# A pair of experts on TensorE: from two column tiles of 64 to three of 32, 32 and 64, the middle one taken by either expert

## The chip, the cores and the metric

The kernel runs as one program on one core of one Trainium2 chip. The metric is the device time of one execution in microseconds (us). The engines named below are TensorE (PE: matrix products; its weight loads are shown apart as PEld), VectorE (DVE), ScalarE (ACT), GpSimd (POOL) and SyncE (SP, which issues most DMAs). A line L845 is line 845 of the kernel before, unless a sentence says that the line is of the kernel after.

## The reference

One decoder layer: two attention branches over 256 prompt tokens and 64 sample tokens, then a mixture of experts over all 320 tokens. The change is in the mixture. There are 32 experts in 4 groups; a token goes to the 2 best experts of its best group, so there are 640 rows of work, unevenly spread over the experts.

```
p_grp = softmax(t @ w_grp); g_sel = argmax(p_grp); g_w = max(p_grp)
le_g = (t @ w_exp) of the chosen group
top_v, top_i = top_k(softmax(le_g), 2); top_v = top_v / sum(top_v)
combine[token, expert] = g_w * top_v for the two chosen experts, 0 elsewhere
hid = t @ w_ein[expert]                     # 1024 -> 512, for each expert
act = silu(hid[:, :256]) * hid[:, 256:] * combine
out += act @ w_eout[expert]                 # 256 -> 1024
```

All of it is float32. The weights of one expert are 2 MB for `w_ein` and 1 MB for `w_eout`.

## The kernel before, in words

The attention part and the projections end some 540 us into the span and are not touched. Then come, in this order:

- **Routing (DVE, lines 1533 to 1630).** Router products on PE (L799), the choice of experts on DVE, and a table that gives each of the 640 rows a slot. Slots come in tiles of 128 rows, one tile for a pair of experts: the first expert of a pair (0, 2, 4, ...) owns rows 0 to 63, the second rows 64 to 127 (`CAP = 64`). Of an expert with more than 64 rows, those beyond go to an extra tile of 64 rows at the end; up to ten extra tiles (five extra pairs) are built. In this part each DVE instruction waits for the one before (`link`). The gathers wait for it.
- **Gather (POOL, L1753).** An indirect DMA fetches the 128 rows of a pair from DRAM, three pairs ahead.
- **The pair loop (PE, lines 871 to 878), 16 pairs.** For pair p: `hidden(p)` (L845), `turn_rows(p + 1)` (L834, eight transposes of the next pair's rows), `pair_output(p - 1)` (L865), `turn_act(p)` (L854, two transposes). `hidden` multiplies for each of 8 slices k of the model width: for expert e = 0 and 1, the 64 columns of that expert's rows as the stationary operand and 512 columns of its own weights as the moving one, into partitions 64e to 64e + 63 of a bank. So two products of 128 x 64 by 128 x 512 stand in a row, on the two halves of PE's columns. `pair_output` does the same for 2 halves of the output and 2 slices j. Each float32 product shows as two weight loads and two MATMUL records in the trace, so a `hidden` is 16 products and 32 records, a `pair_output` 8 and 16.
- **Around it.** ACT and DVE copy the transposed rows (L1095, L1637), form silu times gate (L1101, L1641), copy the transposed activations (L1645) and scale the outputs (L1107, L1651); POOL scatters the 128 result rows to DRAM by an indirect DMA (L1760).
- **Weights (SP, lines 376 to 401).** Three buffers. For p from 3 on, the `w_ein` of pair p (4 MB) is issued when `hidden(p - 3)` is done, the `w_eout` (2 MB) when `pair_output(p - 3)` is done.
- **Extra pairs (lines 880 to 889 on PE, and likewise on every engine).** Each engine reads the number of extra tiles into a register and takes the branch of an extra pair only where there are tiles for it. An extra pair loads its two experts' weights, gathers, computes and scatters like the others, with nothing beside it.
- **The end.** When all scatters have landed, POOL releases the loads of `y_rows` (L419), PE turns and adds them (L894), and the residual, the final norm and the store of y follow.

Nothing but the order of the code sets the order on an engine; there is no scheduler.

Of the kernel before, what the change touches and what calls it, by code (L numbers as in the profile page):

```python
# [12 lines left out]
I32 = mybir.dt.int32  # L13
ALU = mybir.AluOpType
# [3 lines left out]
P = 128  # L18
# [42 lines left out]
C_COS = C_ONE + 128  # L61
C_SIN = C_COS + N
C_LT = C_SIN + N
C_E = C_LT + 128
C_HALF = C_E + E
C_ROW = C_HALF + 2
C_TOK = C_ROW + 128
C_ALL = C_TOK + 8
# [10 lines left out]
def build(nc, vec, x_t, pages, w_ada, w_in, w1, cmp_pages, k_pages, v_pages, win, w_br, w_out,  # L79
          w_ein, w_eout, consts, win_state,  # L80
          o_y, o_kt, o_small, o_va, o_vs, o_zero, o_win, scratch, h_rows, y_rows):
    with ExitStack() as ctx:
# [6 lines left out]
        row_in = ctx.enter_context(nc.sbuf_tensor("rows_of_slots_in", [P, ALLP], I32))  # L89
        row_out = ctx.enter_context(nc.sbuf_tensor("rows_of_slots_out", [P, ALLP], I32))  # L90
        extra = ctx.enter_context(nc.sbuf_tensor("extra_tiles", [1, 1 + EXTRA], I32))
        page_row = ctx.enter_context(nc.sbuf_tensor("page_row", [1, NB * PAGES], I32))
        banks = [ctx.enter_context(nc.psum_tensor(f"bank{i}", [P, 512], F32)) for i in range(8)]

# [175 lines left out]
        s_sq2, s_ss2, s_h2 = sem("squares2"), sem("square_sums2"), sem("moe_in_ready")  # L270

        s_lg, s_lc, s_le, s_l8, s_l8e = sem("logits"), sem("logit_diffs"), sem("group_exp"), sem("expert_diffs"), sem("expert_exp")
        s_hit, s_tab, s_rows, s_wt = sem("slot_hits"), sem("slot_tables"), sem("slot_rows_ready"), sem("slot_weights_ready")
        s_yt = sem("out_rows_turned")
        s_m, s_pos, s_flag = sem("chosen"), sem("positions"), sem("extra_tiles_ready")
        s_ht, s_hr = sem("h_rows_turned"), sem("h_rows_ready")
# [152 lines left out]
        def _(te):  # L429
# [404 lines left out]
                    m = te.transpose(banks[k // 4][:, P * (k % 4):P * (k % 4 + 1)], xeS[p % 3][:, P * k:P * (k + 1)], ident)  # L834
                m.then_inc(s_xt, 1)

            def hidden(p, loaded=None):
                te.wait_ge(*(loaded or (s_wi[p % 3], 16 * (p // 3 + 1))))
                te.wait_ge(s_xtA, p + 1)
                te.wait_ge(s_xtD, p + 1)  # L840
                if p >= 2:
                    te.wait_ge(s_ac, p - 1)
                for k in range(KD):
                    for e in range(2):
                        m = mm(banks[2 + p % 2][CAP * e:CAP * (e + 1), :], xeT[p % 2][:, k, CAP * e:CAP * (e + 1)],  # L845
                               wi2[p % 3][:, e, k, :], start=(k == 0), stop=(k == KD - 1))
                m.then_inc(s_hd, 1)

            def turn_act(p):
# [4 lines left out]
                    m = te.transpose(banks[4 + p % 2][:, P * j:P * (j + 1)], actS[:, p % 2, P * j:P * (j + 1)], ident)  # L854
                m.then_inc(s_at, 1)

            def pair_output(p, loaded=None):
                te.wait_ge(*(loaded or (s_wo2[p % 3], 16 * (p // 3 + 1))))
                te.wait_ge(s_atE, p + 1)
                for half in range(2):  # L860
                    if p:
                        te.wait_ge(s_yA if half == 0 else s_yD, p)
                    for j in range(2):
                        for e in range(2):
                            m = mm(banks[6 + half][CAP * e:CAP * (e + 1), :], actT[:, p % 2, j, CAP * e:CAP * (e + 1)],  # L865
                                   wo2[p % 3][:, e, j, 512 * half:512 * (half + 1)], start=(j == 0), stop=(j == 1))
                    m.then_inc(s_od, 1)

            te.wait_ge(s_rows, 1)
            turn_rows(0)  # L870
            for p in range(PAIRS):
                hidden(p)
                if p + 1 < PAIRS:
                    turn_rows(p + 1)
                if p:
                    pair_output(p - 1)
                turn_act(p)
            pair_output(PAIRS - 1)

            te.wait_ge(s_flag, 1)  # L880
            n_extra = te.value_load(extra[0:1, 0:1], min_val=0, max_val=EXTRA)
            for x in range(EXTRA // 2):
                p = PAIRS + x
                with te.If(n_extra > 2 * x):
                    loaded = (x_w[p % 3], 64 * (x // 3 + 1))
                    turn_rows(p)
                    hidden(p, loaded)
                    turn_act(p)
                    pair_output(p, loaded)
            for t in range(4):  # L890
                te.wait_ge(s_yl[t], 32)
                for c in range(KD):
# [241 lines left out]
        def _(ve):  # L1134
# [438 lines left out]
            link(ve.tensor_copy(pos[R], banks[1][R, 0:4 * E].rearrange("p (t e) -> p t e", e=E)))  # L1573
            link(ve.tensor_copy(cnt[R], banks[1][R, 4 * E:5 * E]))

            link(ve.tensor_scalar(more[R], cnt[R], CAP + 0.5, None, ALU.is_ge))
            for n in range(2, N // CAP):
                link(ve.scalar_tensor_tensor(more[R], cnt[R], n * CAP + 0.5, more[R], ALU.is_ge, ALU.add))
            for k in range(2):
                link(ve.memset(ends[k][R, 0:16], 0.0))  # L1580
            link(ve.tensor_copy(ends[0][R, 16:48], more[R]))
# [3 lines left out]
            end = ends[1][R, 16:48]  # L1585

            link(ve.tensor_tensor(far[R], end, more[R], ALU.subtract))
            link(ve.tensor_scalar(far[R], far[R], float(CAP), float(CAP * (E - 1)), ALU.mult, ALU.add))
            link(ve.tensor_tensor(far[R], far[R], cst[R, C_E:C_E + E], ALU.subtract))
            link(ve.tensor_scalar(over[R], pos[R], CAP - 0.5, None, ALU.is_ge))  # L1590
            link(ve.tensor_tensor(over[R], over[R], far[R].unsqueeze(1).to_broadcast([RT, 4, E]), ALU.mult))
            link(ve.tensor_tensor(pos[R], pos[R], cst[R, C_E:C_E + E].unsqueeze(1).to_broadcast([RT, 4, E]), ALU.add))
            link(ve.tensor_tensor(pos[R], pos[R], over[R], ALU.add))
            rowf = at(rt + 224, 2, 4)
            for r, ch in enumerate((first, second)):
# [24 lines left out]
            link(ve.tensor_copy(row_out[:, :], to))  # L1620
            ve.tensor_copy(row_in[:, :], none).then_inc(s_rows, 1)
            ve.tensor_copy(wtab, banks[3][:, ALLP:2 * ALLP]).then_inc(s_wt, 1)

            which, tab = big[0:1].rearrange("p a b c -> p (a b c)"), at(rt + 1500, 16)
            for k in range(EXTRA):
# [157 lines left out]
def constants():  # L1783
    import numpy as np
    c = np.zeros((P, C_ALL), np.float32)
    r = np.arange(P)
    c[:, C_ID:C_ID + P] = np.eye(P)
    tri = np.where(r[None, :] <= r[:, None], 0.0, NEG)
    c[:, C_TRI:C_TRI + P] = tri
    c[:, C_TRI + 256:C_TRI + 384] = tri  # L1790
    b2, g, q = r // 64, (r % 64) // 32, r % 8
    c[:, C_R:C_R + P] = (b2[:, None] == b2) & (g[:, None] == g) & (q[:, None] == q)
    for i in range(4):
        tok = np.arange(NS)
        ok = (tok[None, :] // NQ == (2 * i + b2)[:, None]) & (tok[None, :] % NQ <= q[:, None])
        c[:, C_NEW + NS * i:C_NEW + NS * (i + 1)] = np.where(ok, 0.0, NEG)
    c[:, C_WIN:C_WIN + 8] = np.where(np.arange(8)[None, :] >= q[:, None], 0.0, NEG)
    for t in range(2):
        ok = (np.arange(NCMPP) * 16 + 31)[None, :] <= (r + P * t)[:, None]
        c[:, C_CADD + NCMPP * t:C_CADD + NCMPP * (t + 1)] = np.where(ok, 0.0, NEG)  # L1800
        c[:, C_C01 + NCMPP * t:C_C01 + NCMPP * (t + 1)] = ok
    c[:, C_IDX:C_IDX + 16] = np.arange(1, 17)
    c[:, C_ONE:C_ONE + P] = 1.0
    pos = np.concatenate([np.arange(NP_), np.tile(1024 + np.arange(NQ), NB)]).astype(np.float32)
    inv = np.float32(10000.0) ** (-np.arange(32, dtype=np.float32) / np.float32(32))
    ang = (inv[r % 32][:, None] * pos[None, :]).astype(np.float32)
    c[:, C_COS:C_COS + N] = np.cos(ang)
    c[:, C_SIN:C_SIN + N] = np.sin(ang) * np.where(r % 64 < 32, -1.0, 1.0)[:, None]
    c[:, C_LT:C_LT + P] = r[:, None] < r[None, :]
    c[:, C_E:C_E + E] = CAP * np.arange(E)  # L1810
    c[:, C_ROW:C_ROW + P] = r[None, :]
    c[:, C_TOK:C_TOK + 8] = 1 + r[:, None] + RT * np.arange(8)[None, :]
    c[:, C_HALF:C_HALF + 2] = (r // 64)[:, None] == np.arange(2)[None, :]
    return c
# [101 lines left out]
```

## Time and profile before

| | us |
|---|---|
| median of 3 runs (lowest, highest) | 922.28 (920.47, 923.59) |
| the profiled execution, its own time | 921.98 |
| its span in the trace | 920.2 |
| mean granted clock of PE, as a share | 0.906 |
| PE busy / DVE busy / ACT busy / POOL busy | 766.7 / 259.9 / 163.4 / 81.5 |

The profiled execution's own time is 1.8 us over its span, and 0.3 us under the median of the runs. Busy time is the union of an engine's instructions. PE is busy for 83% of the span, but a MATMUL record's end is modelled, and records of different column tiles lie over each other, so the starts are what is read below.

### The profile page before, as it was taken

The numbers are of one execution on the slowest core, as the hardware profiler recorded it, in microseconds if no ns is written. First come the engines' busy times: TensorE is split into PE (matmuls) and PEld (weight loads), VectorE is DVE, ScalarE is ACT, GpSimd is POOL, SyncE is SP. The second block draws the span as 40 slices with busy tenths as digits, with TensorE's granted clock in tenths as the row PEclk, the third lists the DMA queues.
The fourth block names the chain that finished last, engine by engine and source line by source line (L and its number), as shares of the span: only waits on it lengthen the run. The fifth ranks groups of instructions, "written<-read, shape, count | busy, mean of one in ns | idle before, by whom it ended". The sixth has DMA issues, their size and how long they took to land.

```text
span 920.2 us, 10780 instructions
## 1 busy us (share of the span) xinstructions
PE 766.7 (83%) x3964; PEld 426.6 (46%) x3964; DVE 259.9 (28%) x792; ACT 163.4 (18%) x401; POOL 81.5 (9%) x119
## 2 busy tenths in 40 slices
PE   2999999999999775987789986389987987876585
PEld 2636665555666542443456655233322322322184
DVE  0223332011000886555512235611111011111005
ACT  2013432111001662222200021011111010110002
POOL 0000000032000342000000000111101001001000
PEclk9999999999999898978899996579999989998756
DMA  9968678252440675799998432148999999986041
GB/s 358 395 212 296 239 274 295 118 226 92 183 183 0 219 286 191 266 346 388 351 411 382 183 132 77 33 174 332 425 422 423 423 423 423 424 334 259 13 104 57
DMA packets 51369, 238.57 MB, mean 259 GB/s; under 512 B 8930, under 2 KB 17122, under 8 KB 39090
## 3 DMA queue, kind: packets, MB, share of 16 engines
q1 hardware_dynamic: 42834, 223.93, 62.2%
q0 software_dynamic: 6176, 11.83, 3.7%
q10 hardware_dynamic: 2304, 2.10, 0.7%
q8 instruction: 33, 0.54, 0.2%
q14 instruction: 22, 0.18, 0.1%
HBM read 236.43 MB, written 18.09 MB: 277 GB/s over the span
## 4 chain that ended last, share of the span: by engine, by line
PE 67%; DMA 19%; DVE 7%; issue 3%; SPq 1%; ACT 1%; POOL 0%; POOLq 0%; DVEq 0%; ACTq 0%
PE bank L484 15%; DMA arena<-in_w_ein 15%; PE bank L845 8%; PE bank L457 6%; PE bank L778 4%; PE bank L787 4%; PE bank L865 4%; PE bank L894 3%; PE bank L440 2%; PE bank L527 2%; DMA arena<-in_w_br 2%; PE bank L681 2%; PE bank L492 1%; DMA arena<-in_w 1%; PE bank L834 1%
## 5 line engine op out<-in xcount | busy, mean ns | idle before, releaser
L845 PE MATMUL bank<-arena 128*64 128x512 f32 x544 | 138.1, 666 | 33.1 <-DMA arena<-in_w_ein 31.3
L484 PE MATMUL bank<-arena 128*128 128x320 f32 x512 | 141.7, 433 | 0.0
L484 PEld LDWEIGHTS bank<-arena 128*128 128x128 f32 x512 | 95.7, 189 | 45.3 <-issue 6.4
L845 PEld LDWEIGHTS bank<-arena 128*64 128x64 f32 x544 | 42.1, 152 | 118.1 <-issue 84.5
L865 PE MATMUL bank<-arena 128*64 128x512 f32 x272 | 62.1, 598 | 1.4 <-issue 1.4
L1637 DVE COPY arena<-bank 128x512 f32<-128x512 f32 x17 | 11.8, 692 | 162.3 <-PE bank L834 162.3
L457 PE MATMUL bank<-arena 128*128 128x512 f32 x128 | 56.8, 594 | 0.0
L1101 ACT ACTIVATE arena<-bank 128x256 f32<-128x256 f32 x17 | 6.5, 385 | 180.0 <-PE bank L845 180.0
L1760 POOL DMA_INDIRECT y_rows<-arena,rows_of_slots_out x17 | 17.1, 1004 | 231.7 <-DVE arena L1651 231.7
L778 PE MATMUL bank<-arena 128*128 128x320 f32 x128 | 36.5, 447 | 1.3 <-DMA arena<-in_w_br 1.3
L457 PEld LDWEIGHTS bank<-arena 128*128 128x128 f32 x128 | 23.4, 187 | 28.5 <-issue 27.5
L787 PE MATMUL bank<-arena 128*128 128x320 f32 x128 | 34.8, 432 | 1.5 <-DVE arena L1489 1.5
L894 PE MATMUL bank<-arena 80*128 80x80 f32 x128 | 27.6, 422 | 10.1 <-DMA arena<-y_rows 10.1
L704 PE MATMUL bank<-arena 128*128 128x128 f32 x80 | 17.3, 385 | 21.4 <-ACT arena L1040 13.7
L865 PEld LDWEIGHTS bank<-arena 128*64 128x64 f32 x272 | 18.5, 136 | 33.5 <-issue 33.5
L957 ACT ACTIVATE arena<-bank 32x320 f32<-32x320 f32 x60 | 25.7, 428 | 41.5 <-PE bank L484 41.0
L894 PEld LDWEIGHTS bank<-arena 80*128 80x128 f32 x128 | 27.4, 333 | 11.0 <-DMA arena<-y_rows 11.0
L778 PEld LDWEIGHTS bank<-arena 128*128 128x128 f32 x128 | 25.0, 196 | 12.4 <-ACT arena L1056 1.4
L834 PE MATMUL bank<-arena 128*128 128x128 f32 x136 | 20.3, 297 | 12.0 <-DMA arena<-h_rows,rows_of_slots_in 12.0
L787 PEld LDWEIGHTS bank<-arena 128*128 128x128 f32 x128 | 24.1, 189 | 12.2 <-DVE arena L1489 2.0
L834 PEld LDWEIGHTS bank<-arena 128*128 128x128 f32 x136 | 16.0, 151 | 25.2 <-issue 18.2
L492 PE MATMUL bank<-arena 128*128 128x1 f32 x64 | 13.8, 352 | 16.2 <-DMA arena<-in_w 16.2
(312 smaller groups left out, 888.9 us busy)
## 6 DMA issues: line engine op xcount, KB each, us to landing
arena<-in_w_ein SPq DMA_DIRECT2D x16, 4096.0 KB, 34.2
arena<-in_w_eout SPq DMA_DIRECT2D x16, 2048.0 KB, 24.8
arena<-in_w_ada SPq DMA_DIRECT2D x12, 2048.0 KB, 9.3
arena<-in_w_in SPq DMA_DIRECT2D x10, 2048.0 KB, 9.9
arena<-in_k_pages SPq DMA_DIRECT2D x64, 320.0 KB, 6.3
arena<-in_v_pages SPq DMA_DIRECT2D x64, 320.0 KB, 9.8
arena<-in_cmp_pages SPq DMA_DIRECT2D x48, 128.0 KB, 9.2
arena<-in_win SPq DMA_DIRECT2D x16, 256.0 KB, 5.0
```

The source lines that it names most:

```text
L440: m = mm(banks[6][32 * j:32 * (j + 1), :], condS[:, k + j, :], ring[q][:, k + j, :], start=(k == 0), stop=(k == 4))
L457: m = mm(banks[2 * v + part][:, :].rearrange("p (j n) -> p j n", n=16), w1_sb[v][:, 8 * part + t, :], xc[:, :, c:c + 16], start=(t == 0), ...
L484: m = mm(banks[c % 4][:, 0:N], ring[q][:, k, P * (c % 4):P * (c % 4 + 1)], hT[:, k, :], start=(k == 0), stop=(k == KD - 1))
L492: m = mm(banks[7][:, v:v + 1], w1_sb[v][:, t, :], pe[:, v, t:t + 1], start=(t == 0), stop=(t == 15))
L527: m = mm(bank[0:tn, 0:width], hT[:, k, t0:t0 + tn], ring[q][:, k, 0:width], start=(k == 0), stop=(k == KD - 1))
L778: m = mm(banks[2 * (c % 2) + a][:, 0:N], wbr_sb[:, 4 * a + k, P * c:P * (c + 1)], src[:, k, :], start=(k == 0), stop=(k == 3))
L787: m = mm(banks[4 + c % 2][:, 0:N], wo_sb[:, k, P * c:P * (c + 1)], mT[:, k, :], start=(k == 0), stop=(k == KD - 1))
L834: m = te.transpose(banks[k // 4][:, P * (k % 4):P * (k % 4 + 1)], xeS[p % 3][:, P * k:P * (k + 1)], ident)
L845: m = mm(banks[2 + p % 2][CAP * e:CAP * (e + 1), :], xeT[p % 2][:, k, CAP * e:CAP * (e + 1)], wi2[p % 3][:, e, k, :], start=(k == 0), stop ...
L865: m = mm(banks[6 + half][CAP * e:CAP * (e + 1), :], actT[:, p % 2, j, CAP * e:CAP * (e + 1)], wo2[p % 3][:, e, j, 512 * half:512 * (half + ...
L894: m = mm(banks[c][:, RT * t:RT * (t + 1)], yR[0:RT, t, r, P * c:P * (c + 1)], ident[0:RT, 0:RT], start=(r == 0), stop=(r == 1))
L957: act(qr[32 * r:32 * (r + 1), c % 3, :], banks[c % 4][32 * (r ^ 1):32 * (r ^ 1) + 32, 0:N], ACT.Copy)
```

## The change

A pair's 128 rows become three column tiles: rows 0 to 31 (the "middle", which belongs to either expert), rows 32 to 63 (always the first expert) and rows 64 to 127 (always the second). Where the first expert has at most 32 rows, the register `mid` is 1, and the tile 0 to 31 is multiplied with the second expert's weights, which so has room for 96 rows; otherwise `mid` is 0 and both have 64. PE reads `mid` for each of the 16 pairs from a small table, and the address of the moving operand of the first tile is formed from it. The routing on DVE works with the new capacities (`room`), and an extra tile is needed only for rows beyond them. For the extra pairs the tiles are the two of 64 as before. The number of DMAs and of instructions on ACT, POOL and SP is unchanged.

```diff
@@ constants of the routing and two small tables @@
 C_COS = C_ONE + 128
 C_SIN = C_COS + N
 C_LT = C_SIN + N
-C_E = C_LT + 128
-C_HALF = C_E + E
+C_WRAP = C_LT + 128
+C_PUT = C_WRAP + E
+C_OWN = C_PUT + E
+C_HALF = C_OWN + E
...
+        whole_i = ctx.enter_context(nc.sbuf_tensor("whole_tiles", [RT, E], I32))
+        middle = ctx.enter_context(nc.sbuf_tensor("middle_tiles", [1, PAIRS], I32))
...
-            def hidden(p, loaded=None):
+            def tiles_of(p):
+
+                if p >= PAIRS:
+                    return [(CAP * e, CAP, lambda w, e=e: w[:, e]) for e in range(2)]
+                mid = te.value_load(middle[0:1, p:p + 1], min_val=0, max_val=1)
+                return [(0, 32, lambda w: w[:, bass.ds(mid, 1)].rearrange("p e k n -> p (e k) n")),
+                        (32, 32, lambda w: w[:, 0]), (CAP, CAP, lambda w: w[:, 1])]
+
+            def hidden(p, tiles, loaded=None):
                 te.wait_ge(*(loaded or (s_wi[p % 3], 16 * (p // 3 + 1))))
                 te.wait_ge(s_xtA, p + 1)
                 te.wait_ge(s_xtD, p + 1)
                 if p >= 2:
                     te.wait_ge(s_ac, p - 1)
                 for k in range(KD):
-                    for e in range(2):
-                        m = mm(banks[2 + p % 2][CAP * e:CAP * (e + 1), :], xeT[p % 2][:, k, CAP * e:CAP * (e + 1)],
-                               wi2[p % 3][:, e, k, :], start=(k == 0), stop=(k == KD - 1))
+                    for r, n, of in tiles:
+                        m = mm(banks[2 + p % 2][r:r + n, :], xeT[p % 2][:, k, r:r + n], of(wi2[p % 3])[:, k, :],
+                               start=(k == 0), stop=(k == KD - 1))
                 m.then_inc(s_hd, 1)
...
-            def pair_output(p, loaded=None):
+            def pair_output(p, tiles, loaded=None):
                 te.wait_ge(*(loaded or (s_wo2[p % 3], 16 * (p // 3 + 1))))
                 te.wait_ge(s_atE, p + 1)
                 for half in range(2):
                     if p:
                         te.wait_ge(s_yA if half == 0 else s_yD, p)
                     for j in range(2):
-                        for e in range(2):
-                            m = mm(banks[6 + half][CAP * e:CAP * (e + 1), :], actT[:, p % 2, j, CAP * e:CAP * (e + 1)],
-                                   wo2[p % 3][:, e, j, 512 * half:512 * (half + 1)], start=(j == 0), stop=(j == 1))
+                        for r, n, of in tiles:
+                            m = mm(banks[6 + half][r:r + n, :], actT[:, p % 2, j, r:r + n],
+                                   of(wo2[p % 3])[:, j, 512 * half:512 * (half + 1)], start=(j == 0), stop=(j == 1))
                     m.then_inc(s_od, 1)
 
             te.wait_ge(s_rows, 1)
             turn_rows(0)
+            te.wait_ge(s_mid, 1)
+            tiles = [tiles_of(0)]
             for p in range(PAIRS):
-                hidden(p)
+                hidden(p, tiles[p])
                 if p + 1 < PAIRS:
                     turn_rows(p + 1)
+                    tiles.append(tiles_of(p + 1))
                 if p:
-                    pair_output(p - 1)
+                    pair_output(p - 1, tiles[p - 1])
                 turn_act(p)
-            pair_output(PAIRS - 1)
+            pair_output(PAIRS - 1, tiles[PAIRS - 1])
 
...
-                    hidden(p, loaded)
+                    hidden(p, tiles_of(p), loaded)
                     turn_act(p)
-                    pair_output(p, loaded)
+                    pair_output(p, tiles_of(p), loaded)
             for t in range(4):
...
-            link(ve.tensor_scalar(more[R], cnt[R], CAP + 0.5, None, ALU.is_ge))
-            for n in range(2, N // CAP):
-                link(ve.scalar_tensor_tensor(more[R], cnt[R], n * CAP + 0.5, more[R], ALU.is_ge, ALU.add))
+            room, fits = at(rt + 1620, PAIRS, 2), at(rt + 1652, PAIRS)
+            link(ve.tensor_scalar(fits[R], cnt[R, 0:E:2], 32.5, None, ALU.is_le))
+            ve.tensor_scalar(room[R, :, 0], fits[R], -32.0, float(CAP), ALU.mult, ALU.add)
+            link(ve.tensor_scalar(room[R, :, 1], fits[R], 32.0, float(CAP), ALU.mult, ALU.add))
+            room = room.rearrange("p i e -> p (i e)")
+            wholei = whole_i[:, :]
+            link(ve.tensor_tensor(more[R], cnt[R], room[R], ALU.subtract))
+            link(ve.tensor_scalar(wholei, more[R], 0.0, CAP - 1.0, ALU.max, ALU.add))
+            link(ve.tensor_scalar(wholei, wholei, 6, None, ALU.logical_shift_right))
+            link(ve.tensor_copy(more[R], wholei))
             for k in range(2):
                 link(ve.memset(ends[k][R, 0:16], 0.0))
             link(ve.tensor_copy(ends[0][R, 16:48], more[R]))
@@ -1585,11 +1607,22 @@
             end = ends[1][R, 16:48]
 
             link(ve.tensor_tensor(far[R], end, more[R], ALU.subtract))
-            link(ve.tensor_scalar(far[R], far[R], float(CAP), float(CAP * (E - 1)), ALU.mult, ALU.add))
-            link(ve.tensor_tensor(far[R], far[R], cst[R, C_E:C_E + E], ALU.subtract))
-            link(ve.tensor_scalar(over[R], pos[R], CAP - 0.5, None, ALU.is_ge))
-            link(ve.tensor_tensor(over[R], over[R], far[R].unsqueeze(1).to_broadcast([RT, 4, E]), ALU.mult))
-            link(ve.tensor_tensor(pos[R], pos[R], cst[R, C_E:C_E + E].unsqueeze(1).to_broadcast([RT, 4, E]), ALU.add))
+            link(ve.tensor_scalar(far[R], far[R], float(CAP), float(CAP * E), ALU.mult, ALU.add))
+            link(ve.tensor_tensor(far[R], far[R], room[R], ALU.subtract))
+            link(ve.tensor_tensor(far[R], far[R], cst[R, C_PUT:C_PUT + E], ALU.subtract))
+            link(ve.tensor_tensor(far[R], far[R], cst[R, C_WRAP:C_WRAP + E], ALU.add))
+            every = [RT, 4, E]
+
+            def wide3(ap):
+                return ap.unsqueeze(1).to_broadcast(every)
+
+            mid4 = at(rt + 1668, 4, E)
+            ve.scalar_tensor_tensor(over[R], pos[R], 0.5, wide3(room[R]), ALU.add, ALU.is_ge)
+            link(ve.scalar_tensor_tensor(mid4[R], pos[R], 0.5, wide3(cst[R, C_OWN:C_OWN + E]), ALU.add, ALU.is_ge))
+            ve.tensor_tensor(over[R], over[R], wide3(far[R]), ALU.mult)
+            link(ve.tensor_tensor(mid4[R], mid4[R], wide3(cst[R, C_WRAP:C_WRAP + E]), ALU.mult))
+            link(ve.tensor_tensor(pos[R], pos[R], wide3(cst[R, C_PUT:C_PUT + E]), ALU.add))
+            link(ve.tensor_tensor(pos[R], pos[R], mid4[R], ALU.subtract))
             link(ve.tensor_tensor(pos[R], pos[R], over[R], ALU.add))
...
+            ve.tensor_copy(middle[:, :], fits[0:1]).then_inc(s_mid, 1)
...
-    c[:, C_E:C_E + E] = CAP * np.arange(E)
+    first = np.arange(E) % 2 == 0
+    c[:, C_OWN:C_OWN + E] = np.where(first, 32, CAP)
+    c[:, C_PUT:C_PUT + E] = P * (np.arange(E) // 2) + np.where(first, 32, CAP)
+    c[:, C_WRAP:C_WRAP + E] = np.where(first, 64, 128)
```

On PE, the place is one turn of the pair loop. Before, a `hidden`, `turn_rows`, `pair_output` and `turn_act`:

```order
289 L845 MATMUL bank<-arena 64x512 x16
290 L834 MATMUL bank<-arena 128x128 x8
291 L865 MATMUL bank<-arena 64x512 x8
292 L854 MATMUL bank<-arena 128x128 x2
293 L845 MATMUL bank<-arena 64x512 x16
```

The same place after, from `turn_rows` on (L838, L877, L866 and L857 are the new lines of `turn_rows`, `pair_output`, `turn_act` and `hidden`; ISA is an operation on PE's registers, 64x512 a product into 64 partitions):

```order
372 L838 MATMUL bank<-arena 128x128 x8
373 L845 TENSOR_LOAD middle_tiles
374 L845 ISA x2
375 L877 ISA
376 L877 MATMUL bank<-arena 32x512 x2
377 L877 MATMUL bank<-arena 64x512
...
387 L866 MATMUL bank<-arena 128x128 x2
388 L857 ISA
389 L857 MATMUL bank<-arena 32x512 x2
390 L857 MATMUL bank<-arena 64x512
391 L857 ISA
392 L857 MATMUL bank<-arena 32x512 x2
```

Where a row of 16 products of one shape stood, the shape now alternates: two products into 32 partitions and one into 64, 8 times in `hidden` and 4 times in `pair_output`, each time behind one register operation. Once for a pair there is the load of the table's entry with two more.

On DVE, the place is the slot table of the routing, behind the copy of the counts. Before:

```order
577 L1574 COPY arena<-bank 80x32
578 L1576 TENSOR_SCALAR arena<-arena 80x32
579 L1578 SCALAR_TENSOR_TENSOR arena<-arena 80x32 x3
...
583 L1587 TENSOR_TENSOR arena<-arena 80x32
584 L1588 TENSOR_SCALAR arena<-arena 80x32
585 L1589 TENSOR_TENSOR arena<-arena 80x32
586 L1590 TENSOR_SCALAR arena<-arena 80x128
587 L1591 TENSOR_TENSOR arena<-arena 80x128
588 L1592 TENSOR_TENSOR arena<-arena 80x128
589 L1593 TENSOR_TENSOR arena<-arena 80x128
```

And after (the rows that are left out are the same in both):

```order
577 L1589 COPY arena<-bank 80x32
578 L1592 TENSOR_SCALAR arena<-arena 80x16
579 L1593 TENSOR_SCALAR arena<-arena 80x16
580 L1594 TENSOR_SCALAR arena<-arena 80x16
...
588 L1609 TENSOR_TENSOR arena<-arena 80x32
589 L1610 TENSOR_SCALAR arena<-arena 80x32
590 L1611 TENSOR_TENSOR arena<-arena 80x32
591 L1612 TENSOR_TENSOR arena<-arena 80x32
592 L1613 TENSOR_TENSOR arena<-arena 80x32
593 L1620 SCALAR_TENSOR_TENSOR arena<-arena 80x128
```

Between the counts and the slots stand 20 instructions of a small shape (80x16 or 80x32) where there were 15, and 7 of 80x128 where there were 4.

## Rows read from the trace of the kernel before

**Rows 1.** The page, costliest groups: busy us, mean ns, idle before it
```profile
L845 PE MATMUL bank<-arena 128*64 128x512 f32 x544 | 138.1, 666 | 33.1 <-DMA arena<-in_w_ein 31.3
```
**Rows 2.** Busy us (instructions) in three stretches: PE, PEld, DVE, ACT, POOL; PEclk, DMA, GB/s
```profile
630.00:660.00 30.00, 30.00 (x150) 11.02 (x148) 5.23 (x10) 4.33 (x8) 4.40 (x5) 1.00 1.01 423
700.00:750.00 50.00, 40.19 (x176) 13.98 (x174) 6.31 (x12) 5.01 (x9) 6.07 (x6) 0.90 1.01 423
872.00:905.00 33.00, 28.03 (x130) 27.84 (x131) 5.53 (x20) 2.82 (x6) 0.12 (x1) 0.50 0.34 80
```
**Rows 3.** Timeline of PE, first pairs: start, us, engine, line, operation, xcount, idle before
```profile
602.49 9.47 PE L845 MATMUL bank<-arena 128*64 128x512 f32 x32 [0.87 <-DVE arena L1637]
611.89 1.09 PE L834 MATMUL bank<-arena 128*128 128x128 f32 x8
614.62 7.09 PE L845 MATMUL bank<-arena 128*64 128x512 f32 x32
621.64 1.09 PE L834 MATMUL bank<-arena 128*128 128x128 f32 x8
622.66 3.65 PE L865 MATMUL bank<-arena 128*64 128x512 f32 x16
626.25 0.44 PE L854 MATMUL bank<-arena 128*128 128x128 f32 x2
633.63 1.09 PE L834 MATMUL bank<-arena 128*128 128x128 f32 x8
```
**Rows 4.** Timeline of the stage's end, PE and DVE
```profile
834.42 3.60 PE L865 MATMUL bank<-arena 128*64 128x512 f32 x16
...
839.26 3.65 PE L865 MATMUL bank<-arena 128*64 128x512 f32 x16 [0.87 <-issue]
...
842.95 0.75 DVE L1651 TENSOR_SCALAR arena<-bank,arena 128x512 f32<-128x512 f32 x1 [3.79 <-PE bank L865]
...
866.91 0.75 DVE L1651 TENSOR_SCALAR arena<-bank,arena 128x512 f32<-128x512 f32 x1 [3.79 <-PE bank L865]
```
**Rows 5.** Timeline of PE where shapes of 32, 64 and 128 columns meet
```profile
36.31 1.92 PE L440 MATMUL bank<-arena 128*32 128x512 f32 x16
...
352.06 1.93 PE L681 MATMUL bank<-arena 128*32 128x512 f32 x16
353.92 1.08 PE L686 MATMUL bank<-arena 128*64 128x512 f32 x4
354.94 1.93 PE L681 MATMUL bank<-arena 128*32 128x512 f32 x16
```
**Rows 6.** Timeline of weight loads (PEld) at the change from L681 to L686
```profile
352.95 0.13 PEld L681 LDWEIGHTS bank<-arena 128*32 128x32 f32 x4 [0.30 <-issue]
353.92 0.20 PEld L686 LDWEIGHTS bank<-arena 128*64 128x64 f32 x4 [0.84 <-issue]
```
**Rows 7.** Timeline of PE where only half of the columns were in use
```profile
176.66 0.64 PE L541 MATMUL bank<-arena 128*64 128x512 f32 x1
176.67 0.69 PE L544 MATMUL bank<-arena 128*64 128x280 f32 x2
...
399.28 0.85 PE L707 MATMUL bank<-arena 128*64 128x128 f32 x3
400.06 0.35 PE L665 MATMUL bank<-arena 128*32 128x64 f32 x4
```
**Rows 8.** Line 881 on PE's sequencer: duration min/median/max in ns, first and last start
```profile
L881 PEldq TENSOR_LOAD <-extra_tiles x1: 490/490/490, 839.3 to 839.3; - x1
L881 PEldq FUSED_REGOPS  x1: 170/170/170, 839.9 to 839.9; - x1
```
**Rows 9.** Timeline of DVE in the slot table
```profile
579.77 1.62 DVE L1576 TENSOR_SCALAR arena<-arena 80x32 f32<-80x32 f32 x1
581.42 0.63 DVE L1578 SCALAR_TENSOR_TENSOR arena<-arena 80x32 f32<-80x32 f32 x3
...
584.93 0.29 DVE L1592 TENSOR_TENSOR arena<-arena 80x128 f32<-80x128 f32 x1
585.25 0.29 DVE L1593 TENSOR_TENSOR arena<-arena 80x128 f32<-80x128 f32 x1
```

More of the change, by code:

```diff
@@ L272, in build @@
         s_lg, s_lc, s_le, s_l8, s_l8e = sem("logits"), sem("logit_diffs"), sem("group_exp"), sem("expert_diffs"), sem("expert_exp")
-        s_hit, s_tab, s_rows, s_wt = sem("slot_hits"), sem("slot_tables"), sem("slot_rows_ready"), sem("slot_weights_ready")
+        s_mid, s_hit, s_tab, s_rows, s_wt = sem("middle_tiles_ready"), sem("slot_hits"), sem("slot_tables"), sem("slot_rows_ready"), sem("slot_weights_ready")
         s_yt = sem("out_rows_turned")
```

## The prediction

> **What bounds the kernel now.** I read the page first, then busy time and DMA by stretch, then the timeline of the pair loop and of its end, and last the places elsewhere in the program where PE changes the width of its column tiles, because the change makes PE do that all the time.
>
> The costliest group is `hidden`, and its idle time is a wait for `w_ein` [rows 1]. The stretches say the same: from 630 to 660 us PE has no gap, from 700 to 750 it is busy for 40 of 50 us, and in both the DMA moves 423 GB/s with all its engines busy [rows 2]. 6.29 MB for a pair at 423 GB/s are 14.9 us. PE without a wait needs 11.99 us for a pair: from one `turn_rows` to the next, 621.64 to 633.63 [rows 3]. So only the first four pairs run at PE's speed, off buffers that were filled before; the others run at DMA's speed. If PE never waited, the fifteenth pair's last step (the DVE scaling L1651) would come at 621.64 + 14 x 11.99 + 8.53 = 798.0, the 8.53 being the two `pair_output`s at the end, 834.42 to 842.95 [rows 4]. It comes at 842.95. So 45.0 us of the stage is what waiting for DMA costs (the page puts 31.3 of it down as waits [rows 1]; most of the rest is the lower clock after them, 0.90 against 1.00 [rows 2]). That is PE's slack: 45.0 / 16 = 2.8 us for a pair.
>
> Behind the sixteen pairs one extra pair runs, since the costliest group counts 544 = 17 x 32 records [rows 1]. The same L1651 ends it at 866.91, 23.96 us later [rows 4]. From there to the span's end at 920.2 are 53.3 us of scatter, reload, turning and norm, which the change leaves alone.
>
> **The change part by part.**
>
> *The extra pair.* Working the routing out from the reference's inputs gives one expert above 64 rows: number 27 with 67. It is the second of its pair, and the first, number 26, has 13. So `mid` is 1 there, 27 has room for 96, and no other expert has over 44. The extra pair goes on every engine, with its 6 MB: -24.0 us. Its cover is nothing, it stands alone, so all of that is gained.
>
> *Routing on DVE.* Five small linked instructions more (20 for 15) at 0.21 (0.63 for three) and three of 80x128 more at 0.32 (584.93 to 585.25) [rows 9]: 5 x 0.21 + 3 x 0.32 = 2.0 us. The gathers and `hidden(0)` wait for this chain, and no weights are fetched meanwhile (the fourth pair's are issued when `hidden(0)` ends), so it counts in full: +2.0. The 1.62 us of L1576 [rows 9] is eight times what its like takes; I take it to reappear in the instruction that takes its place; if it goes or doubles, that is 1.4 us either way. The table `middle` is one more small copy behind the row numbers, and stands beside the gathers: nothing.
>
> *Registers on PE.* Per pair a load of the table (0.49 us), register work (0.17) and 12 register operations, for which 0.17 is the nearest row [rows 8]: 2.7 us on the sequencer. The load of line 881 stands at 839.3, when the `pair_output` issued before it has just begun (839.26) and runs to 842.9 [rows 4, 8]: PE's sequencer is ahead of its array. With a k-step that is longer than the issue of its instructions, I take nothing. If none is covered it is 2.7 x 16 = 43 us.
>
> *Three column tiles.* This decides. Call the products of one slice (k in `hidden`, half and j in `pair_output`) a step; a pair has 8 + 4 = 12. Before, a step is two products on the two halves of the columns, beside each other: 7.02 us for 8 steps (614.62 to 621.64), 0.88 each; 3.59 for the 4 of `pair_output` (622.66 to 626.25) [rows 3]. A group of records on all tiles so comes every 0.44 us, and a step has two groups. The trace has no step of mixed widths. The nearest rows:
> - Four tiles of 32 columns run beside each other: 16 records, four groups, in 1.92 us with the last one's end [rows 5]. Equal tiles of 32 are no problem.
> - Where the width changes it costs: L681 (32 wide, four groups) takes 1.86 us until L686 (64 wide) starts, and L686's two groups take 1.02 until L681 starts again [rows 5], against 1.76 and 0.88 at 0.44 a group. And the weights of the new width are not loaded ahead: PEld stands idle for 0.84 us in front of L686, while within L681 the next weights are in 0.30 us after the last ones [rows 6].
> - That could be because the new tiles lie on columns that are still in use. Two places speak on it. Tiles of one width on different columns run free of each other: of L541 and L544, 64 wide, the second starts two records while the first has one going [rows 7]. L707 then uses columns 0 to 63 alone, three records in a row; L665 has four tiles of 32, two of them on columns 64 to 127, where nothing runs. None of its records starts before 400.06, when the third record of L707, at 0.21 us each behind 399.28, has ended (399.92), and its first four start together [rows 7]. Free columns did not help: PE seems to empty itself before it takes another width.
>
> So in a step after, the two tiles of 32 run beside each other, then the array empties, then the tile of 64 runs alone, then it empties again. By the rows: two groups of L681 with the change behind them, 1.86 - 2 x 0.43 = 1.00 us, and L686's 1.02: 2.02 us for a step. Bounds: below, 0.88, if the three run beside each other; 1.76 if they do not, but the change of width were free. Above, 2.08, if the widths change four times in a step (4 x 0.52, half of L686's 1.02 being 0.51). I take 2.02, since it is read from these same widths and 512 moving columns.
>
> The Trainium skill has this as a rule (TensorEngine Tiling (Array Packing), Key Properties): changing the tiling mode, not just the tile, drains TensorE, while tiles of one mode run in parallel. By it the step is the 2.02 of the rows. The trace agrees as far as L707 and L665 go [rows 7].
>
> `hidden` becomes 8 x 2.02 = 16.16 (+9.14), `pair_output` 8.08 (+4.49), a pair 11.99 + 13.63 = 25.62 us. That is over the 14.9 of DMA: PE is the bound, the DMA waits for buffers, its waits on PE go, and the clock stays at 1.00 as from 630 to 660 [rows 2].
>
> *The sum*, in us of the span. `hidden(0)` starts at 602.49 + 2.0 = 604.5. The next `turn_rows` follows after 9.40 + 9.14 (623.0), the one after it 9.75 + 9.14 later (641.9) [rows 3]. To the last `turn_rows` are 13 x 25.62 (975.0), to the end of `hidden(15)` one more (1000.6), and the last two `pair_output`s take 8.53 + 2 x 4.49 [rows 4]: L1651 at 1018.1 instead of 842.95. The tail of 53.3 makes a span of 1071.4, and 1.8 beside the span 1073. Against the profiled 921.98 (the median is 922.28, the same within 0.3): -45.0 of DMA waits, -24.0, +2.0, +16 x 13.63 = +218.
>
> **The rivals.**
> - *The three tiles run beside each other* (faster). For it: L686 and L681 share all their columns, so the cost there could be theirs alone; L665's two free tiles are issued behind two that were blocked. Against: tiles of one width do pass each other (L544), those of L665 did not. The step is then 0.88, with all register work uncovered a pair is 11.99 + 2.7 = 14.7, still under 14.9, and the time is 921.98 - 24.0 + 2.0 = 900. The point from which it turns: slack and gain together, 45.0 + 24.0 - 2.0 = 67 us over 192 steps, is 0.35 us. Up to a step of 1.23 us the kernel is faster, above it slower.
> - *The issue of PE's instructions shows.* Register operations stand between all steps; uncovered they bring 1073 + 43 = 1116. Against it: the load at 839.3 under running products [rows 8].
> - *The clock falls.* In the turning of the outputs PE is busy for 28 of 33 us and still has a granted clock of 0.50, the lower level of 1.2 GHz [rows 2]. Were the stage to get that, each pair would take twice its 25.6: 1073 + 16 x 25.6 = 1480. Against it: products 512 columns long ran at 1.00, also where widths change (L681's groups take 0.44, as those of the pair loop).
> - *The change doesn't do what it says:* the extra pair stays, because the counts on the chip differ. Then 24.0 us come back, 1097 with mixed tiles at 2.02.
>
> The Trainium skill speaks for the first rival too (TensorE: Matmul & The Clock Gate, Part 3): three column tiles of 32 with 512 columns gave 2.38 times the rate of one, and weight loads are pulled ahead where the row groups don't conflict. Its three tiles are of one width, which the rows of L440 show here as well; on mixed widths it says nothing.
>
> **How the numbers follow.** The mixed step near 2.02 us, with its bounds 1.76 (192 x 0.26 = 50 less, 1023) and uncovered registers (1116): 0.82, with the extra pair's return in it. Tiles beside each other, near 900: 0.14. The low clock: 0.02. Something between, 0.02. The range 1020 to 1120 holds the first case whole, and that is 8 in 10. A measurement of this kernel tells a difference of 0.3%, some 3 us, from none. Faster 0.14; within it 0.01, since that needs a step within 0.02 us of 1.23; slower 0.85.
>
> **What would show it.** In the changed profile, per step: two records of 128*64 alone, then two groups of 128*32, `hidden` 16 us long, `turn_rows` every 25.6 us, PE without a wait for `w_ein`, the DMA under 260 GB/s in the loop. In `hidden`, 16 x 16 MATMUL records of 128*64, and no gather after the sixteenth, show the extra pair gone. `hidden(0)` some 2 us later shows the routing. Wrong: a `hidden` of 7 us with DMA waits as before, or records of 128*64 that start within 0.02 us of those of 128*32.

## The result and the profile after

| | before | after |
|---|---|---|
| median of 4 runs, us (lowest, highest) | 922.93 (920.47, 924.48) | 1066.21 (1066.06, 1068.65) |
| profiled execution, its own time / span | 921.98 / 920.2 | 1066.09 / 1064.2 |
| PE busy | 766.7 | 949.5 |
| data moved by DMA, MB | 238.57 | 232.38 |

The ratio of the times is 1.156, with a 95% interval of 1.153 to 1.159: slower by 143 us. The forecast was 1073, in a range of 1020 to 1120.

The costliest group of the page, to be read against [rows 1], whose DMA wait of 31.3 us is gone:

```profile
L857 PE MATMUL bank<-arena 128*32 (+2 forms) x768 | 257.3, 613 | 1.0 <-DVE arena L1672 1.0
```

It has 768 = 16 x 48 records: 16 pairs, no extra one. Kept apart by form, the three tiles of a step read as follows (PE, from 600 us to 1012 us; same columns). The form with no shape behind it is the one whose address comes from the register:

```profile
L857 PE MATMUL bank<-arena 128*64 128x512 f32 x256 | 138.1, 621 | 0.0
L857 PE MATMUL bank<-arena 128*32 x256 | 135.0, 609 | 1.0 <-DVE arena L1672 1.0
L857 PE MATMUL bank<-arena 128*32 128x512 f32 x256 | 135.0, 609 | 0.0
```

Each form alone covers 135 to 138 us, and all three together 257: about two of them end to end, not one (all beside each other) and not three. The ends of records are modelled and reach into the next ones, so the sum is not exact. The timeline of PE shows the same by starts, to be compared with [rows 3] (L838 is `turn_rows`, L857 `hidden`, L877 `pair_output`, L866 `turn_act`; a merged row carries the shape of its first record):

```profile
601.14 1.94 PE L838 MATMUL bank<-arena 128*128 128x128 f32 x8 [5.80 <-DMA arena<-h_rows,rows_of_slots_in]
604.07 17.98 PE L857 MATMUL bank<-arena 128*32 x48 [0.99 <-DVE arena L1672]
621.98 1.09 PE L838 MATMUL bank<-arena 128*128 128x128 f32 x8
624.34 0.44 PE L866 MATMUL bank<-arena 128*128 128x128 f32 x2 [1.27 <-ACT arena L1110]
624.71 15.95 PE L857 MATMUL bank<-arena 128*32 x48
640.59 1.09 PE L838 MATMUL bank<-arena 128*128 128x128 f32 x8
641.62 8.01 PE L877 MATMUL bank<-arena 128*32 x24
649.56 0.44 PE L866 MATMUL bank<-arena 128*128 128x128 f32 x2
649.93 15.95 PE L857 MATMUL bank<-arena 128*32 x48
665.81 1.09 PE L838 MATMUL bank<-arena 128*128 128x128 f32 x8
```

From 624.71 to 640.59 are 15.88 us for 8 steps: 1.985 us a step, where it was 0.88. From one `turn_rows` to the next, 640.59 to 665.81, are 25.22 us, where it was 11.99. The weight loads (PEld) tell why:

```profile
625.69 0.19 PEld L857 LDWEIGHTS bank<-arena 128*64 128x64 f32 x2 [0.84 <-issue]
626.70 0.14 PEld L857 LDWEIGHTS bank<-arena 128*32 128x32 f32 x4 [0.81 <-issue]
627.68 0.19 PEld L857 LDWEIGHTS bank<-arena 128*64 128x64 f32 x2 [0.84 <-issue]
```

The loader stands idle for 0.84 and 0.81 us, as it did for 0.84 in front of L686 [rows 6], and now twice in every step: the two groups of 32 start at 624.71 and 625.16, and the first weights of the other width come at 625.69, about when the second group has ended. Since ends are modelled in the trace, that the end is waited for rests on the experiments below. The tile of 64 then has 1.01 us for itself (625.69 to 626.70), the two of 32 share 0.98. Busy time in two stretches of the stage (columns as in [rows 2]) shows the bound turned round, PE without a gap at a clock of 1.00, and a third of the DMA idle:

```profile
700.00:750.00 50.00, 50.00 (x165) 10.16 (x164) 4.20 (x8) 3.34 (x6) 4.04 (x4) 1.00 0.65 262
800.00:900.00 100.00, 100.00 (x326) 20.18 (x327) 8.40 (x16) 6.68 (x12) 8.08 (x8) 1.00 0.67 266
```

### The profile page after: what moved, and what is told of

It reads as the page before. It is cut to its first block, busy times and chain, and to the rows that moved or that the text cites. A ratio compares the mean times of both kernels' runs of the same rounds, so it can differ in the third digit from the quotient of the medians.

```text
span 1064.2 us, 11640 instructions
## 1 busy us (share of the span) xinstructions
PE 949.5 (89%) x4290; PEld 429.1 (40%) x4290; DVE 259.0 (24%) x797; ACT 161.7 (15%) x398; POOL 79.5 (7%) x117
## 2 busy tenths in 40 slices
DMA packets 50509, 232.38 MB, mean 218 GB/s; under 512 B 8578, under 2 KB 16770, under 8 KB 38610
## 3 DMA queue, kind: packets, MB, share of 16 engines
q1 hardware_dynamic: 42258, 217.67, 53.2%
## 4 chain that ended last, share of the span: by engine, by line
PE 85%; DVE 6%; DMA 4%; issue 2%; SPq 1%; ACT 1%; POOL 0%; POOLq 0%; DVEq 0%; ACTq 0%
PE bank L857 24%; PE bank L488 13%; PE bank L877 12%; PE bank L461 5%; PE bank L782 3%; PE bank L791 3%; PE bank L909 3%; PE bank L444 2%; PE bank L531 2%; DMA arena<-in_w_br 2%; PE bank L838 2%; PE bank L685 1%; PE bank L496 1%; DMA arena<-in_w 1%; PE bank L619 1%
## 5 line engine op out<-in xcount | busy, mean ns | idle before, releaser
L857 PE MATMUL bank<-arena 128*32 (+2 forms) x768 | 257.3, 613 | 1.0 <-DVE arena L1672 1.0
L877 PE MATMUL bank<-arena 128*32 (+2 forms) x384 | 128.2, 609 | 1.0 <-issue 1.0
L857 PEld LDWEIGHTS bank<-arena 128*32 128x32 f32 (+1 forms) x768 | 43.1, 117 | 203.9 <-issue 203.9
L488 PEld LDWEIGHTS bank<-arena 128*128 128x128 f32 x512 | 95.7, 189 | 45.3 <-issue 6.4
L877 PEld LDWEIGHTS bank<-arena 128*32 128x32 f32 (+1 forms) x384 | 21.5, 117 | 96.9 <-issue 96.9
L1686 DVE TENSOR_SCALAR arena<-bank,arena 128x512 f32<-128x512 f32 x16 | 12.0, 751 | 112.3 <-PE bank L877 112.3
L708 PE MATMUL bank<-arena 128*128 128x128 f32 x80 | 17.4, 388 | 21.2 <-ACT arena L1055 13.5
L461 PEld LDWEIGHTS bank<-arena 128*128 128x128 f32 x128 | 23.4, 188 | 28.5 <-issue 28.3
L782 PEld LDWEIGHTS bank<-arena 128*128 128x128 f32 x128 | 25.0, 196 | 12.6 <-ACT arena L1071 1.6
L791 PEld LDWEIGHTS bank<-arena 128*128 128x128 f32 x128 | 24.1, 189 | 12.2 <-DVE arena L1504 2.0
L838 PE MATMUL bank<-arena 128*128 128x128 f32 x128 | 18.3, 288 | 5.8 <-DMA arena<-h_rows,rows_of_slots_in 5.8
```

Of the source, the lines that this page charges most:

```text
L461: m = mm(banks[2 * v + part][:, :].rearrange("p (j n) -> p j n", n=16), w1_sb[v][:, 8 * part + t, :], xc[:, :, c:c + 16], start=(t == 0), ...
L488: m = mm(banks[c % 4][:, 0:N], ring[q][:, k, P * (c % 4):P * (c % 4 + 1)], hT[:, k, :], start=(k == 0), stop=(k == KD - 1))
L782: m = mm(banks[2 * (c % 2) + a][:, 0:N], wbr_sb[:, 4 * a + k, P * c:P * (c + 1)], src[:, k, :], start=(k == 0), stop=(k == 3))
L791: m = mm(banks[4 + c % 2][:, 0:N], wo_sb[:, k, P * c:P * (c + 1)], mT[:, k, :], start=(k == 0), stop=(k == KD - 1))
L857: m = mm(banks[2 + p % 2][r:r + n, :], xeT[p % 2][:, k, r:r + n], of(wi2[p % 3])[:, k, :], start=(k == 0), stop=(k == KD - 1))
L877: m = mm(banks[6 + half][r:r + n, :], actT[:, p % 2, j, r:r + n], of(wo2[p % 3])[:, j, 512 * half:512 * (half + 1)], start=(j == 0), stop= ...
```

## The experiments

Theory A is that of the prediction: tiles of one width run beside each other; before PE takes a tile of another width, all tiles must have ended, whatever columns they use. Against it stood B, the registers make PE slow; C, a step with more than two products is too much; D, only tiles that share columns wait. The edits are to the changed kernel.

**Four tiles of 32.** The tile of 64 is cut into two. The result is that of the changed kernel.

```diff
                 return [(0, 32, lambda w: w[:, bass.ds(mid, 1)].rearrange("p e k n -> p (e k) n")),
-                        (32, 32, lambda w: w[:, 0]), (CAP, CAP, lambda w: w[:, 1])]
+                        (32, 32, lambda w: w[:, 0]), (64, 32, lambda w: w[:, 1]), (96, 32, lambda w: w[:, 1])]
```

> The tile of 64 columns is cut into two of 32, so a step has four equal tiles of 32; registers, routing and result stay as in the changed kernel. Theory A (the array empties at each change of width): no change of width is left inside hidden or pair_output, the four run beside each other, a step is 0.86 to 0.88 us, a pair 12.0 us on PE, so DMA is the bound again: 922 - 24 + 1.6 = 900 us. Rival B (the register-formed address or the register operations between the steps make PE slow): nothing changes, 1066 us. Rival C (PE takes only two products beside each other, the third waits): a step of four is two groups of two, 1.7 us or more, 1010 us or more.

Measured: 899.36 us (897.71 to 903.35, 4 runs), against 921.92 of the kernel before on the same chip; ratio 0.977, interval 0.973 to 0.982. It beats both kernels. PE's timeline:

```profile
616.39 7.07 PE L857 MATMUL bank<-arena 128*32 x64
623.40 1.09 PE L838 MATMUL bank<-arena 128*128 128x128 f32 x8
624.42 3.64 PE L877 MATMUL bank<-arena 128*32 x32
627.99 0.44 PE L866 MATMUL bank<-arena 128*128 128x128 f32 x2
628.36 7.07 PE L857 MATMUL bank<-arena 128*32 x64
635.37 1.09 PE L838 MATMUL bank<-arena 128*128 128x128 f32 x8
```

64 records take 7.07 us where 32 took 7.09 before [rows 3], a pair 11.97 us (623.40 to 635.37) against 11.99. So more products, the register-formed address and 12 register operations a pair cost nothing that can be seen. B and C fall. The page's row of `hidden` has the waits for `w_ein` back, which had gone from the changed kernel's, so DMA is the bound again:

```profile
L857 PE MATMUL bank<-arena 128*32 128x512 f32 (+1 forms) x1024 | 127.6, 655 | 31.6 <-DMA arena<-in_w_ein 30.6
```

**Two tiles of 64, with the new routing.** It leaves out the choice of weights for the middle rows.

```diff
-                mid = te.value_load(middle[0:1, p:p + 1], min_val=0, max_val=1)
-                return [(0, 32, lambda w: w[:, bass.ds(mid, 1)].rearrange("p e k n -> p (e k) n")),
-                        (32, 32, lambda w: w[:, 0]), (CAP, CAP, lambda w: w[:, 1])]
+                return [(CAP * e, CAP, lambda w, e=e: w[:, e]) for e in range(2)]
```

> The changed kernel with its new routing, but the two column tiles of 64 of the kernel before for every pair and no register (the middle rows always take the first expert's weights, so this leaves out the choice of weights). It prices the extra pair and the routing alone. All theories: 922 - 24.0 for the extra pair + 1.6 for the routing = 900 us; a step 0.88 us. If the removed extra pair were worth less than its 24 us, the time lies above 900.

Measured: 900.75 us (893.99 to 904.29, 4 runs), ratio 0.975, interval 0.969 to 0.981. The extra pair, less the longer routing, was to be worth 22.4 us; the medians differ by 921.92 - 900.75 = 21.2, and the runs lie 10 us apart, so this is confirmed only within some microseconds. The loss of the changed kernel is in how its tiles run: 1066.21 - 900.75 = 165 us.

**Three tiles, fixed addresses.**

```diff
-                return [(0, 32, lambda w: w[:, bass.ds(mid, 1)].rearrange("p e k n -> p (e k) n")),
-                        (32, 32, lambda w: w[:, 0]), (CAP, CAP, lambda w: w[:, 1])]
+                return [(0, 32, lambda w: w[:, 1]), (32, 32, lambda w: w[:, 0]), (CAP, CAP, lambda w: w[:, 1])]
```

> Three tiles of 32, 32 and 64 as in the changed kernel, but the first always takes the second expert's weights by a fixed address: no load of the table and no register operation (leaves out the choice of weights). Theory A: the widths still alternate, a step stays 1.985 us and the time 1066. Rival B: 900 us. Rival C: 1066.

Measured: 1066.43 us (one run). A step is again 1.985 us (`hidden` starts at 624.64, the next line at 640.52). B falls from this side too.

**Three tiles, sorted by width.**

```diff
-                for k in range(KD):
-                    for r, n, of in tiles:
+                for width in (32, 64):
+                    for k in range(KD):
+                        for r, n, of in tiles:
+                            if n == width:
```

(and likewise around `for j in range(2)` in `pair_output`)

> The changed kernel, but in hidden all 8 slices of the two tiles of 32 come first, then all 8 of the tile of 64, and likewise for the 2 slices of each half in pair_output. Changes of width in a pair fall from 24 to 6. Theory A: tiles of different width never overlap, so 48 groups of records at 0.43 us remain, and only the cost of 18 changes goes, (1.985 - 4 x 0.43) / 2 = 0.13 us each: 2.4 us a pair, 1066 - 38 = 1028 us. Rival D (only tiles whose columns are in use are waited for; in the changed kernel the short alternation hides it): the tile of 64 runs beside the two of 32, some 900 us. Rival B: 1066.

Measured: 1027.97 us (one run); theory A had said 1028. PE's timeline:

```profile
636.47 1.09 PE L838 MATMUL bank<-arena 128*128 128x128 f32 x8
637.50 7.47 PE L881 MATMUL bank<-arena 128*32 x24
644.90 0.44 PE L868 MATMUL bank<-arena 128*128 128x128 f32 x2
645.27 14.07 PE L859 MATMUL bank<-arena 128*32 x48
659.27 0.98 PE L838 MATMUL bank<-arena 128*128 128x128 f32 x7
```

A pair takes 22.80 us against 25.22: 2.42 us for 18 changes of width, 0.134 us each. And its weight loads, where inside one `hidden` the width changes:

```profile
628.08 0.12 PEld L859 LDWEIGHTS bank<-arena 128*32 128x32 f32 x2 [0.31 <-issue]
628.50 0.12 PEld L859 LDWEIGHTS bank<-arena 128*32 128x32 f32 x2 [0.31 <-issue]
629.46 0.19 PEld L859 LDWEIGHTS bank<-arena 128*64 128x64 f32 x2 [0.84 <-issue]
629.94 0.14 PEld L859 LDWEIGHTS bank<-arena 128*64 128x64 f32 x1 [0.29 <-issue]
```

Columns 64 to 127 have stood free for the 7 us of the first phase, yet their first weights are loaded at 629.46, after all of it. So the tile of 64 did not run beside the others in the long phases either, and the 900 us of D, as it was put on record, are refuted. D itself is not yet excluded by the time: if PE starts products only in the order of the code, nearly all of the first phase has to pass before the tile of 64 comes up. Only the last group speaks on that case: weights of the other columns could have followed those at 628.50 at once, and came 0.96 us later. The plain test of D is the last pair of runs below.

**The cost of a change of width alone.** Four tiles of 32 in even slices, two of 64 in odd ones. `tiles` here are the four tiles of 32 of the first experiment, and `pair_output` has the same choice by j.

```diff
-                    for r, n, of in tiles:
+                    for r, n, of in (tiles if k % 2 == 0 else [(0, 64, lambda w: w[:, 0]), (64, 64, lambda w: w[:, 1])]):
```

> Four tiles of 32 in the even slices and two tiles of 64 in the odd ones (leaves out the right choice of weights in the odd ones). Each step fills all columns with one width, but the width changes from step to step: 10 changes inside a pair's hidden and pair_output where the changed kernel has 22. It parts the two costs of mixing. Theory A: a change costs 0.13 us and nothing is lost otherwise, since no step mixes widths: a pair takes 12.0 + 1.3 = 13.3 us on PE in the first pairs, which is under the 14.9 of DMA, so the time is 900 us. If a change of width as such were the larger part of the loss (0.55 us each, as the loss of 13.2 us a pair over 24 changes would give), a pair took 17.5 us and the time were some 945 us.

Measured: 904.54 us (one run, on another chip, where the kernel before took 922.97), 4.5 us over the expectation. PE's timeline has the number that was asked for:

```profile
624.59 1.09 PE L838 MATMUL bank<-arena 128*128 128x128 f32 x8
625.61 4.08 PE L877 MATMUL bank<-arena 128*32 x24
629.62 0.44 PE L866 MATMUL bank<-arena 128*128 128x128 f32 x2
629.99 8.09 PE L857 MATMUL bank<-arena 128*32 x48
638.01 1.09 PE L838 MATMUL bank<-arena 128*128 128x128 f32 x8
```

13.42 us a pair, 1.43 over 11.99, for 10 changes: 0.143 us each, close to the 0.134 of the run before, which leaves no room for another loss. The time is not fully explained by "13.4 is under the 14.9 of DMA": from `hidden(0)` to the last L1686 the loop takes 243.98 us (604.42 to 848.40), with four tiles of 32 it takes 238.61 (604.59 to 843.20). Of these 5.4 us, 3.65 come from the start of the last `hidden` on, when no weights are awaited any more (19.22 us against 15.57); some of that is a lower clock in this `hidden`, which takes 9.74 us here and 7.08 there. Still, mixing widths in a program costs little as long as each step fills the columns with one width.

**Two products with a gap between their columns.** First a tile of 32 (columns 0 to 31) and one of 64 (64 to 127):

```diff
                 return [(0, 32, lambda w: w[:, bass.ds(mid, 1)].rearrange("p e k n -> p (e k) n")),
-                        (32, 32, lambda w: w[:, 0]), (CAP, CAP, lambda w: w[:, 1])]
+                        (CAP, CAP, lambda w: w[:, 1])]
```

> The changed kernel without the product of the rows 32 to 63 (leaves that tile out): a step has one tile of 32 on columns 0 to 31 and one of 64 on columns 64 to 127, and columns 32 to 63 stand free between them. Theory A: the two still take turns, a step stays 1.98 us and the time 1066, although a third of the products is gone. Rival D (only tiles that share columns wait) or rival C (PE takes two products beside each other, but not three): a step is 0.88 us and the time 900.

and then the same with `(CAP, 32, lambda w: w[:, 1])`, columns 64 to 95:

> As the run before, but the second tile has 32 columns too (64 to 95; leaves out the rows 32 to 63 and 96 to 127). It differs from it in the width alone. Theory A: both run beside each other, a step is 0.86 to 0.88 us, the time 900. If two products with a gap between their columns could not run together, 1066.

Measured: 1064.79 us and 899.16 us (one run each, on the same chip as the run before). PE with the two widths:

```profile
623.89 15.90 PE L857 MATMUL bank<-arena 128*32 x32
639.72 1.09 PE L838 MATMUL bank<-arena 128*128 128x128 f32 x8
```

and with the one width:

```profile
616.34 7.06 PE L857 MATMUL bank<-arena 128*32 x32
623.34 1.09 PE L838 MATMUL bank<-arena 128*128 128x128 f32 x8
```

The same number of products on columns that don't touch: 15.83 us when their widths differ, 7.00 when they don't. The weight loader stands idle for 0.84 and 0.81 us in turn in the first, for 0.31 in the second. This pair of runs is the plainest proof of A against C and D together: it has two products and not three, and the columns between them are free in both. It also shows that leaving out a third of the products brings almost nothing (1066 to 1065), since the tile left out ran beside another.

## Why the prediction was right

- **What bounded the kernel.** With the tiles harmless the time is 900.75 or 899.36, where 900 had been worked out for the first rival: that prices the extra pair. PE's slack of 45.0 us is not in those two, since DMA bounds them; the changed kernel itself shows it. With the measured pair of 25.22 us and the measured routing the prediction's sum is -45.0 - 24.0 + 1.6 + 16 x 13.23 = +144.3 us, and the profiled executions differ by 1066.09 - 921.98 = 144.1.
- **The step, 2.02 us, measured 1.985.** This term carries nearly all of the 7 us between 1073 and 1066: 192 x 0.035 = 6.7. It was read from L681 and L686 [rows 5]. L681's 1.86 us has four tiles, whose starts lie apart, where the step has two; and L686 has two tiles of 64 where the step has one. Its parts measured 0.98 for the tiles of 32 (1.00 forecast) and 1.01 for the tile of 64 (1.02).
- **Where the loss is.** Of the 25.22 - 11.99 = 13.2 us a pair, 12 x 0.86 = 10.3 are the two groups of records more in each step, since the tile of 64 runs alone, and 22 x 0.134 = 2.9 the changes of width inside `hidden` and `pair_output`.
- **The argument from L707 and L665** [rows 7] was the one on which the chances stood. It pointed the right way but proved nothing by itself, since the tiles on free columns were issued behind two on columns in use, as the prediction said. The two runs with a gap between the columns now show directly what it only suggested.
- **The rules named in the prediction.** The Trainium skill's rule that a change of the tiling mode drains TensorE (TensorEngine Tiling (Array Packing), Key Properties) agrees with every run here in which tiles of 32 and of 64 meet: the loader stood idle for at least 0.81 to 0.84 us before the first weights of the other width, where inside one width it is 0.29 to 0.31. No run here measures the Trainium skill's 2.38-fold rate of three tiles over one (TensorE: Matmul & The Clock Gate, Part 3); the nearest is that four tiles of 32, with 512 moving columns, took 7.07 us for 8 steps, two of 32 took 7.06 and two of 64 took 7.09.
- **Registers: nothing, as taken.** On PE's sequencer the register operation of a step takes 46 ns, not the 170 of L881 [rows 8]:

```profile
L857 PEldq FUSED_REGOPS  x128: 46/46/65, 604.0 to 985.7; - x128
L845 PEldq TENSOR_LOAD <-middle_tiles x16: 296/302/498, 601.2 to 965.4; - x16
```

- **Routing: +2.0 forecast, +1.6 measured.** `hidden(0)` starts at 604.07, 1.58 us later than before. DVE from the counts on:

```profile
579.76 0.35 DVE L1592 TENSOR_SCALAR arena<-arena 80x16 f32<-80x16 f32 x1
580.14 0.89 DVE L1593 TENSOR_SCALAR arena<-arena 80x16 f32<-80x16 f32 x1
580.23 0.82 DVE L1594 TENSOR_SCALAR arena<-arena 80x16 f32<-80x16 f32 x1
...
581.30 0.67 DVE L1598 TENSOR_SCALAR whole_tiles<-arena 80x32 int32<-80x32 f32 x1
...
585.14 0.29 DVE L1620 SCALAR_TENSOR_TENSOR arena<-arena 80x128 f32<-80x128 f32 x1
585.35 0.28 DVE L1621 SCALAR_TENSOR_TENSOR arena<-arena 80x128 f32<-80x128 f32 x1
585.66 0.29 DVE L1622 TENSOR_TENSOR arena<-arena 80x128 f32<-80x128 f32 x1
```

  (L1588 and L1589, before these rows, start within 0.02 us of where their like stood.) The small shapes take 5.38 us (579.76 to 585.14) for 4.58, where 1.05 more had been said: most of the 1.62 us of L1576 came back, spread over L1592, L1593, L1594 and L1598. The large shapes take 0.78 more instead of 0.96: L1620 and L1621 are not linked and start 0.21 apart, as do the next two, where a linked one takes 0.32. The start of `hidden(0)` alone would not be a measure: in the other runs with this routing it lies between 602.93 and 609.10.
- **The tail** is 53.2 us (L1686 at 1011.01, span 1064.2), as before. The clock there is again 0.50, and 1.00 in the stage, so the stage did not fall to the low clock of the third rival.
- **One small miss:** the DMA was to stay under 260 GB/s in the loop, and moved 262 and 266. The weights alone are 6.29 MB in 25.22 us, 249 GB/s; I had left the gathers and scatters out. With 640 rows of 4 KB fetched and written over 16 pairs, some 0.33 MB a pair, an estimate is 262.

## What to carry to other kernels

Before column tiles are packed, write down each product's width. In these runs (float32, 512 moving columns, clock 1.00) those of one width ran beside each other for the price of one; a product of another width waited for all before it, even where its columns were free, and cost its whole time plus some 0.13 to 0.14 us at each change. If one product needs 32 columns, cut its neighbours to 32 as well: here that turned 1066 us into 899, also 23 us under the kernel before. And look for the price of an unusual sequence in other stages of the same trace; two short rows on other lines foretold this kernel's step to 2%.

## What the runs showed of the hardware that was not expected

- Twice the instructions came free: with four tiles of 32 a step issues 8 weight loads, 8 MATMUL records and a register operation in 0.88 us, and a pair took 11.97 us against 11.99.
- A register operation on PE takes 46 ns where it forms an address of a product, and 151 to 170 ns behind a load into a register; none of it showed in the time.
- The times of variants bound by DMA spread over 6 to 10 us (897.71 to 903.35 and 893.99 to 904.29), those bound by PE over 2.6 (1066.06 to 1068.65). That the DMA makes the difference is not shown: in the profiled run with two tiles of 64 (904.29, the longest) `hidden(0)` starts only at 609.10, where the run with four tiles of 32 has 604.59, and its loop to the last L1684 takes 240.2 us against 238.6. Most of what it was late had come before the loop.
- What makes single small DVE instructions of the routing take 0.7 to 1.6 us instead of 0.2 stays open; no run was made on it.
